# Attention weights transposed piece by piece, two pieces behind the scores, with all weighing on GpSimd

### What does this kernel compute?

```python
def _sb_block(q, k, v, q_pos, k_pos, bias):
    z = jnp.einsum('bqhd,bkhd->bhqk', q, k) * (SB_HEAD_DIM ** -0.5)
    z = z + bias[None, :, None, None]
    vis = k_pos[None, :] < q_pos[:, None]
    log_keep = jnp.where(vis, jax.nn.log_sigmoid(-z), 0.0)
    after = lax.cumsum(log_keep, axis=3, reverse=True) - log_keep
    a = jnp.where(vis, jnp.exp(jax.nn.log_sigmoid(z) + after), 0.0)
    return jnp.einsum('bhqk,bkhd->bqhd', a, v)
```

### Which lines change?

Pieces are whole blocks of 128 keys, counted so that the meta tokens share a block with the padding in front of them; there are 32 as before. A piece is transposed and multiplied by the values in the same order in which it was scored. TensorE's order becomes: scores of piece n, transposition of piece n-2, values of piece n-3. The sum over a step begins at the nearest keys and ends at the farthest. The weights live in rings of pieces in place of rows. GpSimd does every weighing. VectorE scans piece n ahead of the copies of piece n-2 (before, it scanned one piece behind the scores); the scan's idle second operand is a column of SBUF in place of PSUM. The output of a step alternates between two PSUM banks, and the two bf16 constants are made at the start of the stage before. In the cut diff, "..." stands for what is left out, removed lines of the kernel above most of all.

```diff
         self.q_low = [p.sb(f"f_q_low{b}", [P, OWN_TOK], F16, stack=st) for b in range(2)]
+        self.ident16, self.mask16 = (p.sb("f_" + n, [P, P], BF16, stack=st) for n in ("ident16", "mask16"))
...
+            dve.tensor_copy(ahead.ident16[:, :], p.ident).then_inc(s["cast"], 1)
+            dve.tensor_copy(ahead.mask16[:, :], p.con[:, C_NM:C_NM + P]).then_inc(s["cast"], 1)
...
 LAG = 2
-RING = 6
 KEEPS = 4
-VECTOR_EACH = 3
+RING = 4
 COPY_EACH = 3
 Z_SCALE = SD ** -0.5 / (QK_SCALE * QK_SCALE)
...
 def row_pieces(t):
...
+    n = -(-(t + 1) // 4)
+    sizes = [(t + 1) // n + (i < (t + 1) % n) for i in range(n)]
+    ends = [t + 1 - sum(sizes[:i]) for i in range(n + 1)]
+    return [(b, a) for a, b in zip(ends, ends[1:])]
 def prompt_attention(p, ahead, samples):
     nc, ps = p.nc, p.ps
...
+    L = N_META + SEQ
     steps = [(hp, r) for hp in range(PAIRS) for r in ORDER]
...
+    pieces = [(s, i, b0, b1) for s, (_, r) in enumerate(steps) for i, (b0, b1) in enumerate(row_pieces(r + 1))]
+    N = len(pieces)
+    first_piece = [n for n, piece in enumerate(pieces) if piece[1] == 0] + [N]
     v_loaded, k_loaded = ahead.v_loaded, ahead.k_loaded
...
+    z_acc, z_read, kept, scanned, weighed = p.sem("z_acc"), p.sem("z_read"), p.sem("kept"), p.sem("scanned"), p.sem("weighed")
     turned, at_out, av_done = p.sem("A_turned"), [p.sem("AT_first_head"), p.sem("AT_second_head")], p.sem("av_done")
...
+    o_copied, filled = p.sem("po_copied"), p.sem("pa_filled")
     nil_set = p.sem("pa_nil_set")
     samples.sems(p)
     with ExitStack() as st:
...
         v, k = ahead.v, ahead.k
         keep = [sb(f"keep{i}", P, L + 1) for i in range(KEEPS)]
-        a = [sb(f"a{i}", P, W) for i in range(RING)]
...
+        a = [sb(f"a{i}", P, HALF) for i in range(2 * RING)]
+        a_meta = [sb(f"a_meta{i}", P, HALF) for i in range(4)]
+        at = [sb(f"at{i}", P, HALF) for i in range(4)]
+        nil = sb("nil", P, 1)
         block = p.block(st)
         p.stage_sems += [*v_loaded, *k_loaded]
...
+        Z_BANK, T_BANK, O_BANK = 0, 4, 6
         HEADS = (slice(0, SD), slice(SD, P))
...
-            return e == 1 and 0 <= n < first_piece[-1] - 1 and n % VECTOR_EACH == 0
...
+        def columns(n):
+            _, _, b0, b1 = pieces[n]
+            return max(0, P * b0 - M0), P * b1 - M0
+        def width(n):
+            return columns(n)[1] - columns(n)[0]
+        def last_key(s):
+            return columns(first_piece[s])[1]
+        def z_of(n, e):
+            return ps[:, Z_BANK + 2 * (n % 2) + e, 0:width(n)]
+        def with_meta(n):
+            return pieces[n][2] == 0
+        def weights_tile(n, e):
+            if with_meta(n):
+                return a_meta[2 * (pieces[n][0] % 2) + e]
+            return a[2 * ((n - pieces[n][0]) % RING) + e]
+        def weights_of(n, e):
+            lo = M0 if with_meta(n) else 0
+            return weights_tile(n, e)[:, lo:lo + width(n)]
+        def shared_with(n):
+            if with_meta(n):
+                before = [m for m in range(n) if with_meta(m) and (pieces[n][0] - pieces[m][0]) % 2 == 0]
+            else:
+                before = [m for m in range(n) if not with_meta(m) and (n - pieces[n][0] - m + pieces[m][0]) % RING == 0]
+            return before[-1] if before else None
+        def keep_at(n, e):
+            s, (lo, hi) = pieces[n][0], columns(n)
+            off = L - last_key(s)
+            return keep[(2 * s + e) % KEEPS], off + lo, off + hi
+        def output_of(s, half=slice(0, P)):
+            return ps[half, O_BANK + s % 2, 0:P]
         @block.sync
         def _(sp):
...
                 sp.wait_ge(z_acc, START + first_piece[len(ORDER) * (hp - 1)])
                 ahead.load_keys(p, sp, hp)
...
+                sp.wait_ge(av_done, START + first_piece[len(ORDER) * (hp - 1)])
                 ahead.load_values(p, sp, hp)
         @block.tensor
         def _(pe):
...
+            def scores(n):
+                s, i, _, _ = pieces[n]
                 hp, r = steps[s]
...
+                lo, hi = columns(n)
                 if s % len(ORDER) == 0 and i == 0:
                     pe.wait_ge(k_loaded[hp % 2], START + ahead.KEYS * (hp // 2 + 1))
                 at = OWN_AT.index(r + 1) * P
                 if n >= 2:
                     pe.wait_ge(z_read, START + n - 1)
+                for e in range(2):
+                    pe.matmul(z_of(n, e), ahead.q_high[hp % 2][:, e, at:at + P], k[hp % 2][:, e, lo:hi], start=True, stop=False)
                 for e, half in enumerate(HEADS):
...
+                    m = pe.matmul(z_of(n, e), ahead.q_low[hp % 2][half, at:at + P], k[hp % 2][half, e, lo:hi], start=False, stop=i > 0)
                 if i == 0:
                     for e in range(2):
...
+                        m = pe.matmul(z_of(n, e)[:, width(n) - P:width(n)], ahead.ident16[:, :], ahead.mask16[:, :], start=False, stop=True)
                 m.then_inc(z_acc, 1)
...
-                if g == 0:
-                    all_weighed(pe, first_piece[s + 1])
...
+            def turn(n):
+                _, _, b0, b1 = pieces[n]
                 for e in range(2):
...
+                    pe.wait_ge(weighed, START + 2 * n + e + 1)
+                    if n:
+                        pe.wait_ge(at_out[e], START + n)
+                    for b in range(b1 - b0):
+                        m = pe.transpose(ps[:, T_BANK + e, b * P:(b + 1) * P], weights_tile(n, e)[:, b * P:(b + 1) * P], p.ident)
                     m.then_inc(turned, 1)
...
+            def values(n):
+                s, i, b0, b1 = pieces[n]
                 hp, r = steps[s]
...
+                if i == 0:
+                    if s % len(ORDER) == 0:
+                        pe.wait_ge(v_loaded[hp % 2], START + 16 * (hp // 2 + 1))
+                    if s >= 2:
+                        pe.wait_ge(o_copied, START + s - 1)
                 for e in range(2):
...
+                    pe.wait_ge(at_out[e], START + n + 1)
+                for b in range(b1 - b0):
                     for e, half in enumerate(HEADS):
...
+                        m = pe.matmul(output_of(s, half), v[hp % 2][:, b0 + b, SD * e:SD * e + SD],
+                                      at[(2 * n + e) % 4][:, b * P:(b + 1) * P], start=(i == 0 and b == 0), stop=(b0 + b == b1 - 1 and b0 == 0))
                 m.then_inc(av_done, 1)
...
-            pe.wait_ge(cast, START + 2)
...
+            for n in range(N + LAG + 1):
+                if n < N:
+                    scores(n)
+                if 0 <= n - LAG < N:
+                    turn(n - LAG)
+                if 0 <= n - LAG - 1:
+                    values(n - LAG - 1)
+        def weights_out(eng, copy, n, e):
+            eng.wait_ge(turned, START + 2 * n + e + 1)
+            if n >= 2:
+                eng.wait_ge(av_done, START + n - 1)
+            w = (pieces[n][3] - pieces[n][2]) * P
+            copy(at[(2 * n + e) % 4][:, 0:w], ps[:, T_BANK + e, 0:w]).then_inc(at_out[e], 1)
         @block.scalar
         def _(act):
...
+            def gates(n):
+                s, i, _, _ = pieces[n]
+                hp = steps[s][0]
                 act.wait_ge(z_acc, START + n + 1)
                 if i == 0 and 2 * s >= KEEPS:
...
+                    act.wait_ge(weighed, START + 2 * first_piece[s - KEEPS // 2 + 1])
                 for e in range(2):
                     h = 2 * hp + e
...
+                    row, lo, hi = keep_at(n, e)
+                    act.activation(row[:, lo:hi], z_of(n, e), ACT.Sigmoid, scale=-Z_SCALE, bias=p.small[:, 16 + h:17 + h]).then_inc(kept, 1)
+                if shared_with(n) is not None:
+                    act.wait_ge(turned, START + 2 * shared_with(n) + 2)
                 for e in range(2):
                     h = 2 * hp + e
...
+                    m = act.activation(weights_of(n, e), z_of(n, e), ACT.Sigmoid, scale=Z_SCALE, bias=p.small[:, 8 + h:9 + h])
                 m.then_inc(z_read, 1)
             def copy(out, src):
...
             def outputs(s):
                 hp, r = steps[s]
...
+                act.wait_ge(av_done, START + first_piece[s + 1])
                 at = OWN_AT.index(r + 1) * P
...
+                copy(p.oc_own[:, hp, at:at + P], output_of(s)).then_inc(o_copied, 1)
+            for n in range(N + LAG + 2):
+                if n < N:
+                    gates(n)
+                if 0 <= n - LAG < N and (n - LAG) % COPY_EACH:
+                    weights_out(act, copy, n - LAG, 0)
+                if n - LAG - 1 in first_piece[1:]:
+                    outputs(first_piece.index(n - LAG - 1) - 1)
         @block.vector
         def _(dve):
             def scan(n):
...
                 for e in range(2):
+                    row, lo, hi = keep_at(n, e)
                     dve.wait_ge(kept, START + 2 * n + e + 1)
...
                     before = 1.0
...
+                    if pieces[n][1]:
                         dve.wait_ge(scanned, START + 2 * n + e - 1)
...
```

(164 more changed lines are left out.)

24 lines of the change are left out of this document (1 added, 23 removed).

### What does the profiler show before the change?

One profiled execution on the slowest core, in us unless ns is written; L12 is line 12 of the kernel. 1 busy time (PEld: TensorE's weight loads), 2 busy tenths in 40 slices (PEclk: granted clock), 3 DMA queues, 4 the chain that ended last, 5 costly groups with the idle time before them and its releaser, 6 DMA issues. The chain is left out here.

```text
span 870.9 us, 14715 instructions; the slowest of 8 cores (858.2 to 870.9 us)
## 1 busy us (share of the span) xinstructions
PE 767.1 (88%) x5763; PEld 502.9 (58%) x5763; DVE 520.4 (60%) x940; ACT 349.9 (40%) x730; POOL 328.8 (38%) x301
## 2 busy tenths in 40 slices
PE   1989999899899999998998948879996899987895
PEld 1767797355555555555545437768885266664452
DVE  5666573255676783865597424445554889863434
ACT  4534442425435271444242203423332867734210
POOL 1225434112534516443141604443321547745411
PEclk9999999899999999998999988989999599998998
DMA  7455331325437353354412836463310636417300
GB/s 218 143 151 167 109 108 61 92 37 92 152 70 163 75 68 157 63 156 94 123 59 77 181 125 175 112 164 100 108 50 16 177 86 158 149 50 245 96 26 26
DMA packets 97331, 97.47 MB, mean 112 GB/s; under 512 B 37197, under 2 KB 81089, under 8 KB 96238
## 3 DMA queue, kind: packets, MB, share of 16 engines
q1 hardware_dynamic: 94702, 88.14, 37.9%
q0 software_dynamic: 2560, 8.39, 3.3%
HBM read 69.99 MB, written 26.52 MB: 111 GB/s over the span
## 5 line engine op out<-in xcount | busy, mean ns | idle before, releaser
L912 PE MATMUL ps<-hT_hi,c_w_hi 128*128 128x512 f16 (+1 forms) x480 | 164.1, 351 | 5.2 <-DVE c_w_lo L1143 4.3
L912 PE MATMUL ps<-hT_lo,c_w_hi 128*128 128x512 f16 (+1 forms) x480 | 163.9, 350 | 0.0
L912 PE MATMUL ps<-hT_hi,c_w_lo 128*128 128x512 f16 (+1 forms) x480 | 163.2, 350 | 0.0
L1417 POOL TENSOR_TENSOR c_w_lo<-w_raw,c_w_hi 128x1024 f16<-128x1024 f32 x23 | 64.2, 2791 | 137.1 <-ACT w_raw L993 137.1
L494 PE MATMUL ps<-wt_hi,hT_hi 128*128 128x264 f16 (+2 forms) x296 | 85.6, 289 | 7.9 <-DVE wt_lo L424 2.9
L494 PE MATMUL ps<-wt_hi,hT_lo 128*128 128x264 f16 (+2 forms) x296 | 85.5, 289 | 0.0
L494 PE MATMUL ps<-wt_lo,hT_hi 128*128 128x264 f16 (+2 forms) x296 | 85.5, 289 | 0.0
L912 PEld LDWEIGHTS ps<-hT_hi,c_w_hi 128*128 128x128 f16 x480 | 47.5, 99 | 49.7 <-DVE c_w_lo L1143 4.4
L912 PEld LDWEIGHTS ps<-hT_hi,c_w_lo 128*128 128x128 f16 x480 | 47.3, 99 | 46.4 <-issue 1.9
L912 PEld LDWEIGHTS ps<-hT_lo,c_w_hi 128*128 128x128 f16 x480 | 47.3, 98 | 43.7 <-issue 1.5
L545 ACT ACTIVATE h<-ps,lnT 128x128 f32<-128x128 f32 x136 | 49.2, 468 | 50.3 <-PE ps L487 50.1
(11 more groups left out here) (409 smaller groups left out, 1672.2 us busy)
## 6 DMA issues: line engine op xcount, KB each, us to landing
w_raw<-w_blocks SPq DMA_DIRECT2D x24, 512.0 KB, 4.1
xin<-x SPq DMA_DIRECT2D x17, 512.0 KB, 4.8
d_ld<-chan SPq DMA_DIRECT2D x17, 512.0 KB, 4.8
v_rows<-vb SPq DMA_DIRECT2D x17, 256.0 KB, 2.5
chan<-c_y_v SPq DMA_DIRECT2D x4, 1088.0 KB
chan<-c_y_k SPq DMA_DIRECT2D x4, 1088.0 KB
k_split<-c_y_k SPq DMA_DIRECT2D x4, 1032.0 KB, 4.9
d_dense<-mats SPq DMA_DIRECT2D x17, 192.0 KB, 2.8
```

The costliest lines, as they stand in the source:

```text
L912: m = pe.matmul(ps[:, ci if full else OWN_BANK, 0:width], pairs[n % 3][a][:, c, :], src[b][:, c, c0:c0 + width], start=(c == 0 and k == 0) ...
L1417: pool.tensor_tensor(pairs[n % 3][1][:, :, :], raw[n % 2][:, :, :], pairs[n % 3][0][:, :, :], ALU.subtract).then_inc(w_low, 1)
```

### What were the times without the change?

| | |
|---|---|
| median of 3 runs | 888.32 us (873.56 to 903.9) |
| profiled execution | 872.69 us; span of its slowest core 870.9 us |
| spans of the cores | 858.2 to 870.9 us, granted clock 0.946 to 0.953 |
| busy in the span | PE 767.1 us (88%), DVE 520.4 (60%), ACT 349.9 (40%), POOL 328.8 (38%) |
| attention stage | 672.8 to 784.7 us |
| in it | first score 674.62, first transposition 693.49, last scores start 766.3, last weighing ends 771.6 us |

### Faster or slower?

Run time went up by 2.4%.

The changed kernel took 895.87 us (median of 4 runs, 894.42 to 898.92). The ratio to the kernel before is 1.0245, with a 95% interval of 1.0187 to 1.0302, some 21 us more. In some executions of any kernel here the cores of a die run at a lower clock and take longer, and the ratio leaves those out: its base is the two fast executions of the kernel before, 873.56 and 876.18 us, and not the median of 888.32 us. The forecast was 870 us with a range of 861 to 886: wrong in the sign. The profiled execution spans 892.8 us on its slowest core, core 5, and 877.9 us on core 7, whose attention stage began earlier.

A forecast was written before the change was run, and what follows sets the result against it. Three engines (PE, DVE, POOL) bound the attention stage; 88 + 6 + 10 + 11 less 3 plus 1 gave 113 us at most, 108 expected against 112, so 872.7 us becomes 870, range 861 to 886.

The forecast's parts named there:

- its way to the other side: Attention stage: scans with two SBUF inputs and GpSimd weighings stretch each other by a tenth, 6 us each; near 880 us.
- Filling both ends of the stage: Attention stage's lopsided start and end get filled; 108 us expected against 112, a gain of 4 us.
- the earlier start: Attention stage's start: PE's first product no longer waits for the casts (5.93 us idle before it), giving 1 to 2 us.
- TensorE's work and its clock: PE in the attention stage: 88 us at full clock, plus some 6 us for about 12 us at half clock.
- the ring of turning, copying and scanning: PE, copy and scan take about 3.1 us a piece rather than PE's 2.75, 11 us of waits, partly absorbed.
- All weighing on GpSimd: Attention stage: VectorE loses 8.3 us of weighing to GpSimd, whose 53 weighings (931 ns) become 64.

### Why was the prediction wrong?

**The main cause is one idle column that moved from PSUM to SBUF.** VectorE's scan takes two inputs and ignores the second. With the second in PSUM, as before, the scans averaged 986 ns; with both in SBUF, 1270 ns, and GpSimd's weighings, which read SBUF too, stretched with them. Putting only that column back into PSUM in the changed kernel (and, to free a bank, the outputs into one) took the ratio to the kernel before from 1.0245 to 0.9994; the two were timed on different occasions, each against the kernel before on the same chip. Putting only that column into SBUF in the kernel before, with nothing else touched, made it 1.0215 times as long. In both directions the attention stage, first scan to the next stage, moved by 15 us or more: 120.7 to 105.5 us, and 104 to 120 us.

**How it acts, as the timelines show.** A pair of scans of 512 columns took 2.45 us beside a pair of weighings of 2.14 us when the scan had one input in PSUM. With two in SBUF both took 3.41 us, and the two filled 4.49 us together, almost the sum, 4.59: the engines took turns. The single instructions show it: each weighing ended 0.88 us after the scan before it had ended, each scan 1.08 us after the weighing before it. Inside the changed kernel there is a comparison as well (core 5, scans of 384 columns): the three that no weighing or gather of GpSimd overlapped took 957 ns, the 17 that had one beside them for at least four fifths of their length 1433 ns. With the column in PSUM the same two kinds took 967 and 990 ns. The Trainium skill states this, SBUF — State Buffer, section "Who interferes with whom": a VectorE instruction with two SBUF inputs contends with a GpSimd instruction that reads SBUF, since its second input comes through the read interface that both share, and one with at most one SBUF input, outside the 2-port performance modes, does not. The trace agrees with both halves, by 3.41 us against 2.14 and 2.45 us. That the second input is a single column, read over and over and then ignored, did not help.

**The step that failed was the price of this term.** The prediction's sum had nothing for it. It named the mechanism only as its way to the other side, priced at a tenth of the scans and weighings, 6 us, which ended near 880 us, and it gave a slowdown of over 2% a chance of 0.07. It measured 29% on the scans (986 to 1270 ns) and 20% on the weighings of 384 columns (920 to 1104 ns), and VectorE, which carries the scans, had been busy 9.23 of 10 us in mid-stage before the change. 64 scans times 0.28 us are 18 us for VectorE; 15 of them came out in the stage. The trace before had the price in it, since VectorE's eleven weighings do have two SBUF inputs (core 7):

```profile
707.57 2.00 POOL L2183 TENSOR_TENSOR f_a<-f_a,f_keep 128x384 f32<-128x384 f32 x2 [2.41 <-DVE f_keep L2136]
708.24 0.60 DVE L2150 TENSOR_TENSOR f_a<-f_a,f_keep 128x384 f32<-128x384 f32 x1
710.11 1.70 POOL L2183 TENSOR_TENSOR f_a<-f_a,f_keep 128x384 f32<-128x384 f32 x2 [0.54 <-DVE f_keep L2136]
...
733.20 2.03 POOL L2183 TENSOR_TENSOR f_a<-f_a,f_keep 128x384 f32<-128x384 f32 x2
733.60 0.90 DVE L2150 TENSOR_TENSOR f_a<-f_a,f_keep 128x384 f32<-128x384 f32 x1
...
751.75 0.55 DVE L2150 TENSOR_TENSOR f_a<-f_a,f_keep 128x400 f32<-128x400 f32 x1
```

A pair of GpSimd's weighings took 1.70 us without one of VectorE's beside it and 2.00 or 2.03 us with one. VectorE's own took 0.55 us where GpSimd weighed nothing, and 0.60 to 0.91 us beside a weighing. So an overlap cost GpSimd about 0.3 us and VectorE up to that. As an estimate, 64 scans at 0.3 us would have given 19 us for VectorE, three times the 6 us.

**Filling both ends of the stage: right in kind, and hidden.** The prediction gave 4 us to a shorter fill, a shorter drain and the earlier start. With the column alone put back they did not show (0.9994). With the gathers moved off the end as well, the ratio was 0.9954 (0.9937 to 0.9972), 4 us; with the burst of gathers spread too, 0.9945, and the stage 99.2 us against 105.1. The earlier start came as forecast: TensorE's idle time before its first product of the stage fell from 5.93 to 4.11 us, 1.8 us where 1 to 2 were named. It lies ahead of the first scan. Two pieces of lead were enough while the scans were stretched: three in the changed kernel left the stage at 123 us. Three with the column in PSUM were not run.

**TensorE's work and its clock: about right.** The prediction took 88 us of work at the full clock and 6 us more for some 12 us at half clock. Before the change TensorE was busy about 101 us in the stage, and a stretch of 27 us at its start lay at a granted clock of 0.50 (1.2 GHz). After it TensorE was busy 91 us; the first such stretch took 14 to 20 us, two later ones took 10 us more, and the wait at the barrier began another. With the column back in PSUM it was busy 86 to 89 us, and the first stretch took 14 us at most. This busy time holds what the lower clock adds to the work, and it fell by 10 us: neither TensorE's work nor its clock made the stage longer.

**The period of a piece: about right.** The prediction estimated 3.1 us a piece for the ring of turning, copying and scanning. With the column in PSUM the first scan to the last took 92.8 to 95.3 us for 31 steps, 3.0 to 3.1 us each; in the kernel before it had been 90.2 to 91.9 us, 2.9 to 3.0 us each. In the changed kernel they took 108.7 to 110.0 us, 3.5 us each.

**The stage's end was not in the sum either.** GpSimd has four gathers left behind its last weighing. Before, it was through with weighing well ahead of PE, since transposes lagged by up to eight pieces; the last gather was issued at 775.45 us and the next stage's first product came at 784.77, after 1.3 us of waiting. Two pieces behind, GpSimd and PE end together, the gathers come at the very end, and PE stood 5.9 to 6.8 us at the barrier. Moving the gathers ahead of the last weighings, in the kernel with the column in PSUM, brought that wait back to 1.3 us on seven of eight cores and the stage from 105.5 to 100.7 us. So the changed kernel, without the main cause, gained 4 to 5 us elsewhere in the stage and lost 5 us here. That is why it stood level with the kernel before (0.9994).

**All weighing on GpSimd was not the cause.** With eleven weighings back on VectorE, and the column in SBUF, the stage was 1.0 us shorter. With all 64 on GpSimd and the column in PSUM, nothing was lost.

**What stays open.** The ratio of the changed kernel stands for 21 us, its stage for 15.6. Between the two profiled executions the slowest core lost 12.1 us in front of the stage and 15.0 us in it, and took 5.2 us less behind it, 21.9 us in all. After the change it reached its first scan at 689.5 us, and the other cores at 674.8 to 683.1, while before the change the cores did at 672.5 to 681.9. No run here tells what delayed that core. The two bf16 casts that moved into the stage before were not tried by themselves.

### What carries over to other kernels?

Before an operand of a two-input VectorE instruction is moved into SBUF, see whether GpSimd reads SBUF at the same time: an operand that is ignored counts as well, and both engines pay. Price it from instructions of that kind that already overlap in the trace, not from a guess. When a pipeline's lead is cut, look at what the old lead hid: here a burst of gathers in mid-stage (up to 3.6 us of PE waiting), and gathers left for the end of the stage (5 us at the barrier).

### What did the runs show of the hardware?

- An instruction that waits for the other engine does so inside its own row. In the changed kernel weighings of 512 columns took 1.45 and 2.00 us in turn with scans of 1.45 and 2.04 us; with the column in PSUM such weighings averaged 1.10 us and such scans 1.24 us.
- GpSimd's gathers stretch too when scans have two inputs in SBUF: the twelve of the samples' keys averaged 993 ns with the column in PSUM, 1273 ns in the changed kernel; the first of a burst of four took 1.73 us.
- A barrier behind GpSimd's gathers is late by more than the gathers' own rows. On core 5 of the changed kernel the last one's row ends at 806.71 us and the next stage starts at 811.8, 5.1 us later; on the others it was 4.2 us or more. What GpSimd does in between has no row.
- A stall was followed by a lower clock. In the changed kernel TensorE stood idle for 3.61 us up to 784.73 us. The stretch of 780 to 790 us had a granted clock of 0.67, between 1.00 ahead of it and 0.99 behind it: part of it at the lower level, 1.2 GHz, part at 2.4 GHz. The eight transposes right behind the stall took 2.16 us, against 1.09 us for eight at the full clock before the change.
